# Fourteen cache copies split: seven ahead of a wait, seven behind the last cache part

## The edit

All transfers stay; seven copies are handed to the queue before SyncE waits for the rotated rows, and seven once all 80 cache parts are used and the convolution's state rows are stored.

```diff
             load_w(24)
             load_w(25)
+            copies(7)
 
             sp.wait_ge(rope_ok, 1)
             sp.dma_start(okp, qkv_p[:, :, DA:2 * DA]).then_inc(out_s, 16)
...
             load_w(26)
             load_w(27)
-            copies(14)
             sp.wait_ge(out_s, 16 * (2 + 2 * NB))
             sp.wait_ge(qk_T, 16)
             load_part(0)
...
             sp.wait_ge(kv_used, 2 * PARTS * NB)
             sp.wait_ge(zrow_s, 32)
+            copies(7)
             sp.wait_ge(att_lo, 2)
             sp.dma_start(xt[:, 1:3, :], xp_v).then_inc(x_in, 16)
             sp.dma_start(xt[0:TS, 0, :], xs_v).then_inc(x_in, 16)
```

## The computation

```python
q, k, v, z, gb = split_projection(h_s, w_in[i])
q, k = rope(q, pos_s), rope(k, pos_s)
k_all = jnp.concatenate([state_attn_k[i].astype(k.dtype), k], axis=1)
v_all = jnp.concatenate([state_attn_v[i].astype(v.dtype), v], axis=1)
att = combine_branches([dilated_branch_sample(q, k_all, v_all, w // d, d) for w, d in DIL_PAIRS])
...
ksl.append(k_all[:, n_all - keep_s:])   # keep_s = 2048 of 2056 rows
vsl.append(v_all[:, n_all - keep_s:])
...
# layer_tail: output projection, layer norm, expert mixer (top-k, gather), layer norm, gate
mixed = jnp.einsum('bte,ed->btd', mixed, w_out)
h = layer_norm(DEEPNORM_ALPHA * h + mixed, ln1_g, ln1_b)
```

## The kernel as it stood

| what | value |
|---|---|
| median of 3 runs | 2485.63 us (2481.57 to 2492.94) |
| the profiled execution's span | 2483.8 us |
| TensorE (PE) busy | 1899.5 us, 76% |
| VectorE (DVE) busy | 1699.6 us, 68% |
| GpSimd (POOL) busy | 1114.7 us, 45% |
| ScalarE (ACT) busy | 975.8 us, 39% |
| DMA, mean | 356 GB/s, 883.58 MB |
| copy of the key cache, issue to landing, median | 11.4 us |
| key part of the cache, issue to landing, median | 10.7 us |

### Profiler output for the unedited kernel

One profiled execution on the slowest core, in us unless ns is written; L12 is line 12 of the kernel. 1 busy time (PEld: TensorE's weight loads), 2 busy tenths in 40 slices (PEclk: granted clock), 3 DMA queues, 4 the chain that ended last, 5 costly groups with the idle time before them and its releaser, 6 DMA issues.

```text
span 2483.8 us, 27262 instructions
## 1 busy us (share of the span) xinstructions
PE 1899.5 (76%) x10395; PEld 1570.1 (63%) x10395; DVE 1699.6 (68%) x2335; ACT 975.8 (39%) x1603; POOL 1114.7 (45%) x484
## 2 busy tenths in 40 slices
PE   6998889899979855344233331899999999999898
PEld 5875678787769735334133230777777777777676
DVE  1065222522156988887899998899898989997723
ACT  3223122223223221111299993544444444444332
POOL 3663233335636446777766887122221222221154
PEclk9998899999979987667655555999999999999899
DMA  9997999997889869899999999899999999998657
GB/s 347 389 378 264 378 422 405 393 382 270 331 320 354 327 263 407 354 421 421 421 373 389 415 411 377 326 393 376 385 381 348 344 368 367 375 388 305 211 186 262
DMA packets 131824, 883.58 MB, mean 356 GB/s; under 512 B 19026, under 2 KB 20626, under 8 KB 55604
## 3 DMA queue, kind: packets, MB, share of 16 engines
q1 hardware_dynamic: 76404, 479.23, 50.9%
q0 software_dynamic: 55296, 402.68, 40.3%
HBM read 871.28 MB, written 141.63 MB: 408 GB/s over the span
## 4 chain that ended last, share of the span: by engine, by line
issue 31%; PE 23%; DMA 15%; POOL 15%; DVE 14%; ACT 2%; POOLq 0%; SPq 0%; ACTq 0%; DVEq 0%
DMA v_raw<-in_peer_v 8%; PE psum L1571 7%; PE psum L1573 7%; PE psum L1572 7%; POOL w_lo L561 6%; POOL expert_rows L591 6%; DMA expert_rows<-in_peer_u,experts 6%; DVE expert_rows L1373 5%; DVE v_lo L1504 2%; POOL gate_w_lo L561 2%; DVE expert_rows L1439 2%; DVE x_tokens L1448 2%; ACT v_hi L904 1%; PE psum L1918 1%; DMA ansposed_expert_rows<-in_peer_u,experts 1%
## 5 line engine op out<-in xcount | busy, mean ns | idle before, releaser
L561 POOL TENSOR_TENSOR w_lo<-w_raw,w_hi 128x2048 fp32r<-128x2048 f32 x80 | 375.6, 4695 | 462.7 <-ACT w_hi L622 462.7
L591 POOL DMA_INDIRECT expert_rows<-in_peer_u,experts x238 | 467.4, 1964 | 187.1 <-DVE expert_rows L1373 117.3
L1571 PE MATMUL psum<-v_hi,gate_matrix_hi 128*128 128x512 f32 x1024 | 406.6, 397 | 33.5 <-DVE v_lo L1504 33.4
L904 ACT ACTIVATE v_hi<-v_raw 128x1024 fp32r<-128x1024 f32 x256 | 271.2, 1061 | 401.7 <-DMA v_raw<-in_peer_v 317.3
L1373 DVE SCALAR_TENSOR_TENSOR expert_rows<-expert_rows,x_tokens 128x2048 f32<-128x2048 f32 x174 | 393.6, 2290 | 47.3 <-DMA expert_rows<-in_peer_u,experts 45.1
L1572 PE MATMUL psum<-v_lo,gate_matrix_hi 128*128 128x512 f32 x1024 | 400.0, 391 | 0.0
L1573 PE MATMUL psum<-v_hi,gate_matrix_lo 128*128 128x512 f32 x1024 | 399.8, 390 | 0.0
L1504 DVE TENSOR_TENSOR v_lo<-v_raw,v_hi 128x1024 fp32r<-128x1024 f32 x256 | 310.8, 1221 | 77.5 <-ACT v_hi L904 76.1
L622 ACT ACTIVATE w_hi<-w_raw 128x2048 fp32r<-128x2048 f32 x80 | 153.2, 1915 | 374.6 <-PE psum L1573 273.8
L1571 PEld LDWEIGHTS psum<-v_hi,gate_matrix_hi 128*128 128x128 f32 x1024 | 192.6, 188 | 98.9 <-issue 35.5
L1873 PE MATMUL psum<-one_hot_first_gated,one_hot_second 128*128 128x128 f32 x448 | 107.9, 418 | 169.6 <-ACT one_hot_first_gated L808 166.4
(11 more groups left out here) (346 smaller groups left out, 3520.5 us busy)
## 6 DMA issues: line engine op xcount, KB each, us to landing
v_raw<-in_peer_v SPq DMA_DIRECT2D x256, 512.0 KB, 7.3
out<-in_state_attn_k SPq DMA_DIRECT2D x64, 1020.0 KB, 11.4
out<-in_state_attn_v SPq DMA_DIRECT2D x64, 1020.0 KB, 10.4
w_raw<-in_w_in SPq DMA_DIRECT2D x48, 1024.0 KB, 8.3
cache_part<-in_k_parts SPq DMA_DIRECT2D x40, 1024.0 KB, 10.7
cache_part<-in_v_parts SPq DMA_DIRECT2D x40, 1024.0 KB, 12.4
w_raw<-in_w_out SPq DMA_DIRECT2D x16, 1024.0 KB, 6.9
w_raw<-in_peer_wq SPq DMA_DIRECT2D x16, 1024.0 KB, 7.2
```

Of the source, the lines that this page charges most:

```text
L561: nc.gpsimd.tensor_tensor(l_, r_, h_.bitcast(f32), ALU.subtract).then_inc(w_lo_ready, 1)
L591: pool.indirect_dma_start(ring[slot_of(n)][:, :], None, u_tab, bass.IndirectOffsetOnAxis(idx_p[:, t - 1, j:j + 1], 0)).then_inc(u_in[slot_ ...
L904: A(vhi[m % HS][:, :], vrl[m % RL][:, :], ACT.Copy).then_inc(vh_ok, 1)
L1571: MM(out, lh, rh, start=start, stop=False)
```

## Measured

New time over old: 1.004, so close to no change.

The kernel became slower: 2497.85 us median of 12 runs (2485.99 to 2505.3), against 2484.78 us of the kernel before in 12 runs (2477.47 to 2492.94). The ratio over all runs is 1.004, 95% interval 1.0021 to 1.0059, a loss of 5 to 15 us; the two medians alone give 1.005.

The account below looks back on a forecast made before the run. The prediction took cached attention to be bound by nearly full DMA engines, with TensorE waiting for cache parts. From 2485.6 us, minus 13 gained there, plus 8 given back in the output projection, it forecast 2480.5 us, range 2468 to 2491.

Parts of the forecast that it names:

- What bounds the attention, and batch 0: Cached attention: DMA nearly full, TensorE waits for cache parts; batch 0's five parts take about 5 us, not 12, gaining 7.
- The gain over all batches: End of cached attention: most of TensorE's 13.2 us of waits for key parts should go, a gain of 13 us.
- What the late copies give back: Output projection: seven copies ahead of token rows and a weight piece give back 7 to 9 us, 8 in the sum.
- The start: Behind the last cache part: late copies start after about 566 us, and 8 to 11 us of them fit for nothing.
- The queue: Ahead of the output weight piece: seven copies need 7 x 3.2 = 22 us, token rows 6; piece lands near 597.
- The sum: Whole kernel: 2485.6 - 13 + 8 = 2480.6 us, attention's gain less what the output projection gives back.
- The way in which the prediction saw it end slower: Only batch 0 gains 7 us, the late copies cost 14 in the output projection: 2493 us; slower by over 0.5%: 0.11.

## Review

### Why the prediction was wrong

**The cause.** The change moves fourteen copies of 1020 KB from ahead of the first cache part: seven to an earlier, idle place, seven behind the last part, ahead of the output projection's loads. The seven late copies made the kernel slower. They fill the one queue that also brings the token rows and the weights, so the fourth output weight piece came 17.9 us late and TensorE stood still for 17.2 us in a stage that has no slack. With seven moved to the early place and the other seven left in the old one the kernel took 2479.8 us (0.995 of before, interval 0.9928 to 0.9972); with seven left in the old place and seven moved behind the last part, 2498.8 us on the same chip, 19.0 us more; with seven early, four in the old place and only three behind the last part, 2477.6 us (0.995, interval 0.9917 to 0.9983).

**What bounds the attention, and batch 0: right.** The prediction read that TensorE waits for the first cache parts behind the fourteen copies, and gave batch 0 a gain of 7 us. After the change its 80 products took 4.5 us without a gap, where before they were spread over 12 us, and the attention ended 6.9 us earlier (554.1 against 561.0 us). Waits between the groups of products are only part of those 12 us. The clock granted to TensorE was 0.72 there before and 1.00 after, and the last three groups of 16 products took 1.7 to 1.9 us where the first two took 1.07; the prediction's 5 us for the batch hold this, without naming it.

```profile
278.00:290.00 12.00, 7.25 (x76) 2.70 (x80) 0.00 (x0) 1.25 (x1) 4.51 (x1) 0.72 1.01 425
278.00:290.00 12.00, 12.00 (x148) 10.29 (x137) 6.52 (x18) 3.42 (x3) 4.60 (x1) 1.00 0.97 372
```

The first row is the kernel before, the second the changed one: the stretch and its length in us, busy us and instructions of TensorE, of its weight loads, of VectorE, ScalarE and GpSimd, then the granted clock, the busy share of the DMA engines and GB/s.

**The gain over all batches: the step failed.** It was taken that most of TensorE's 13.2 us of waits for key parts would go with the shorter queue, for 13 us in all. They fell to 6.4 us. Batch 0 had 5.5 of the 13.2, and these went; the 7.7 us of the later batches fell by 1.3 only. The six waits left stand in two batches, from 341.7 to 346.9 and from 450.6 to 455.5 us, both after a batch that has two weight pieces of TensorE work beside it and not three. Such waits were there before (7.7 us from 320 to 540 us), and the four other arrangements of the copies that were run, with none to seven ahead of the first part, have 5.8 to 6.7 us in all. The queue's backlog at 230 us had long been worked off by then. The three parts that TensorE asked for from 341.4 us on were issued at 335.6 us at the earliest, after SyncE had waited 4.1 us for TensorE to free a buffer. That the seven part buffers come free too late fits this and SyncE's waits for them (104 us in all after the change); that more buffers would remove the waits was not tested. The term should have been read from where in time the waits lie, not from their total.

**What the late copies give back: the mechanism was right, the size was not.** The prediction had the copies ahead of the token rows and of the fourth output weight piece, in a stage with no slack, and priced it at 8 us, the piece being late by 7.2 us. It was late by 17.9 us: 5.8 more by the start and 4.9 by the queue. TensorE stood still for 17.2 us, and with 2.1 us for the clock the stage lost 19.3 us. The three terms that were short:

- The start. The copies were taken to start at about 566 us in the old time, 559 with the earlier attention. They are issued behind a wait for the store of the convolution's rows, which took 7.5 us and was hidden before behind a longer wait, so they started at 564.8. About 6 us of the idle stretch counted as free had passed, and to the issue of the token rows at 569.5 us only 4.7 were left, where 8 to 11 us were taken. With the copies issued ahead of that wait, 7.5 us sooner after the attention's end, the weight piece came only 1.9 us nearer to it, as another weight piece and a copy were still ahead of them; this term can be recovered only in part.
- The queue. Token rows were put at 6 us; with nothing ahead of them they take 8.2 to 9.9 us to land, and 27.0 to 28.5 us behind the seven copies. From the first copy's issue to the weight piece 35.9 us passed, where 7 x 3.2 + 6 + 2.6 = 31 were taken: 24.2 us to the landing of the last copy (22 taken), some 9 to that of the token rows (6 taken), and 2.6 for the piece. The price of one more copy, 3.2 us, was right: four copies fewer brought the piece 13.0 us nearer. What was left out is some 2 us that the first copy needs beyond its share, and 3 us of the token rows.
- The clock. After standing still TensorE was granted half its clock, 1.2 GHz, and its first piece took 9.4 us (from 607.3 to 616.7) where one takes 7.3: 2 us more.

**The sum.** 2485.6 - 13 + 8 became, by stages, - 6.9 + 19.3 = + 12.4 us, and the medians differ by + 13.1. The way in which the prediction saw it end slower, a gain of only 7 us and a backlog that costs its full 14, is the path that was taken, and is itself 5 us short in the second term: it gave 2493 us. The range ended at 2491 us, though; the measured median is 2497.85. The largest chance, 0.65, went to a time within 0.5% of before, and the ratio of 1.004 lies there (by the two medians alone, 1.005, at the edge), but that is luck: it comes of a gain half as large as taken and a loss more than twice as large, and not of the small gain of the sum. A loss that had been sized from two windows of idle DMA time deserved a wider range than the gain that had been read from single rows.

The loads did wait their turn: the last copy landed at 589.0 us, the token rows, issued at 569.5, by about 598, and the weight piece, issued at 574.2, at 600.8. The Trainium skill states such an order (DMA: Bandwidth & Descriptors, Queues, rings and completion order): on each DMA engine the entries of a queue are taken in the order of the ring. The trace agrees, by the 27.0 to 28.5 us of the token rows behind the copies.

### What to carry to other kernels

Bulk transfers that nobody waits for cost nothing only while the queue behind them is not wanted before they have drained: count their time from the moment of issue to the deadline of the next load behind them (here 564.8 to 582.8 us for 35.9 us of queue), and put no more there than fit. The token rows and the weight piece themselves took 11.7 of these 18 us, so by an estimate from these numbers one copy fits; with three TensorE waited 3.6 us, and with seven 17.2. Before a total of waits is booked as a gain, look where in time its pieces lie; only those near the backlog go with it. A change with two halves is best tried by halves: here one was worth 0.5% and the other took more than that.

### What the runs showed of the hardware

- Copies of 1020 KB from DRAM to DRAM cost 3.2 us of queue each: 53 us for fourteen, two weight pieces and a part before the change, 13.0 us for four between the kernels with seven and with three behind the last part.
- After 17.2 us without work the clock granted to TensorE was half (0.50 from 595 to 610 us, 1.2 GHz), and the first matmul of 512 columns lasted 0.80 us and the next seven 0.63, against 0.39 us from 611 us on at 2.4 GHz. The Trainium skill has an idle TensorE throttled until activity releases it (TensorE: Matmul & The Clock Gate, Part 1); the trace agrees. A stall in this stage cost about 2 us more than its length, and a short one as much as a long one: with three copies behind the last part TensorE waited 3.6 us, its next matmuls lasted 0.63 us too, and the stage took 5.6 us longer than before; with seven it waited 17.2 us and took 19.3 longer.

```profile
595.00:600.00 5.00, 0.00 (x0) 0.00 (x0) 0.00 (x0) 0.00 (x0) 0.00 (x0) 0.50 0.97 306
600.00:605.00 5.00, 0.00 (x0) 0.00 (x0) 0.00 (x0) 3.62 (x2) 2.26 (x1) 0.50 1.28 547
605.00:610.00 5.00, 2.71 (x6) 2.17 (x7) 0.00 (x0) 0.20 (x1) 4.96 (x2) 0.50 0.38 113
```

These are stretches of the changed kernel (columns as in the rows of 278 to 290 us above; the third number from the right is the granted clock): the DMA engines are busy while TensorE waits, since the token rows and the fourth and fifth output weight piece are landing.
